# A hybrid decoder layer on eight cores: loads and tail in another order, the high products of a pair's halves together, two norms summed with a matrix of ones

## The edit

- Loads: `mix_w` goes out at chunk 20 instead of 14, the sample's gating weights and `mix_b` at 24 instead of 20.
- Start of q: GpSimd makes the distances ahead of the previous block's power; v's gelu moves from the second kv pair to the first; the decode constants on VectorE move from the first kv pair to the second q pair.
- Products: where the two halves of a pair follow each other, TensorE does the high products of both and then the low products of both. ScalarE's copy into `w_hi` now waits for the high products of the chunk that held the buffer (`high_used`), not for all of that chunk.
- Norms 2 and 3: a 128x128 matrix of ones (a broadcast column) times the squares gives the sum of all features in every partition at once, 130 columns. VectorE scales it and adds epsilon, GpSimd takes the power over 128x130, and the result stands in `rstd_b`; the matmuls that spread it are gone. For norm 2 the factor that was multiplied in afterwards goes into the scale.
- Tail: the last pair's last two chunks are taken tile by tile, so that the first output tile is complete before the second begins. The residual is added by VectorE from PSUM, ScalarE no longer takes out the low sums of this pair, and each of its two tiles is squared alone. The sums of squares all come behind the last products. The final multiply and the store go in three parts (4, 2 and 2 tiles), the second store from ScalarE's queue.

```diff
--- before
+++ after
...
 RAW, RING = 8, 8
+Y_PARTS = (slice(0, KH), slice(KH, KT - 2), slice(KT - 2, KT))
...
             "gain_ready", "x_16_ready", "xp_16_ready", "a_16_ready", "b_16_ready", "h_16_ready", "x2_16_ready", "r_16_ready"))
-        low_out, added = sem("low_out"), sem("added")
+        low_out, added, high_used = sem("low_out"), sem("added"), sem("high_used")
+        tile_summed, last_y_ready = sem("tile_summed"), sem("last_y_ready")
         x_squared, x_g_ready, prev_ss, prev_var, prev_rstd = (sem(n) for n in ("x_squared", "x_g_ready", "prev_ss", "prev_var", "prev_rstd"))
...
                     sp.dma_start(nsink[:, :], sinks.to_broadcast([P, H])).then_inc(small_in, 16)
-                if c == 14:
+                if c == 20:
                     sp.dma_start(mix_w[:, :, :], sgu_t).then_inc(mix_w_in, 16)
-                if c == 20:
+                if c == 24:
                     sp.dma_start(w00[:, :], sgu_w00.to_broadcast([P, KT])).then_inc(sgu_in, 16)
...
                     sp.dma_start(sgu_v_out, sgu_v_col[:, :]).then_inc(stored, 16)
-            for half in range(2):
-                sp.wait_ge(y_done, half + 1)
-                ks = slice(half * KH, (half + 1) * KH)
-                sp.dma_start(y_out[:, ks, :], y[:, ks, :]).then_inc(stored, 16)
-            sp.wait_ge(stored, 6 * 16)
+            for n in (0, 2):
+                sp.wait_ge(y_done, n + 1)
+                sp.dma_start(y_out[:, Y_PARTS[n], :], y[:, Y_PARTS[n], :]).then_inc(stored, 16)
+            sp.wait_ge(stored, 7 * 16)
...
                 if m >= RING:
-                    act.wait_ge(chunk_used, SPLIT[m - RING] + 1)
+                    act.wait_ge(high_used, m - RING + 1)
                 copy(w_hi[:, m % RING], raw[:, m % RAW], W_SCALE).then_inc(hi_ready, 1)
...
-                if p in WHOLE_PAIRS:
+                if p in WHOLE_PAIRS or p == NPAIR - 1:
                     return
...
             def first_half(p):
-                if p == FIRST["kv"] + 1:
+                if p == FIRST["kv"]:
...
                     nc.scalar.activation(sq_2[:, tiles(p), :], x2[:, tiles(p), :], ACT.Square).then_inc(squared[2], 1)
-                if stage == "down":
+                if p == NPAIR - 1:
+                    for n in range(2):
+                        act.wait_ge(last_y_ready, n + 1)
+                        nc.scalar.activation(sq[:, KT - 2 + n, :], y[:, KT - 2 + n, :], ACT.Square).then_inc(squared[3], 1)
+                elif stage == "down":
                     act.wait_ge(y_ready, j + 1)
...
                     high_inner(FIRST["down"] - FIRST["up"] - 3 + CHUNKS[c][1])
+            act.wait_ge(y_done, 2)
+            act.dma_start(y_out[:, Y_PARTS[1], :], y[:, Y_PARTS[1], :]).then_inc(stored, 16)
...
                 to_16(xp_16[:, :, :], xp_hi[:, :, :]).then_inc(xp_16_ready, 1)
+            def wide_variance(n, scale):
+                dve.wait_ge(ss_ready, ss_count(n))
+                ts(rstd_b[:, :], spread_of(B_STAT), scale / D, scale * EPS, ALU.mult, ALU.add).then_inc(var_ready, 1)
...
                     return
+                highs_ = ps[:, slot(p):slot(p) + 2, 0:TT]
+                if p == NPAIR - 1:
+                    for n in range(2):
+                        dve.wait_ge(tile_summed, n + 1)
+                        chain.link(tt(low_sums[:, p % LOWS, n, :], ps[:, slot(p) + n, TT:2 * TT], x2[:, KT - 2 + n, :], ALU.add))
+                        tt(y[:, KT - 2 + n, :], highs_[:, n, :], low_sums[:, p % LOWS, n, :], ALU.add).then_inc(last_y_ready, 1)
+                    return
                 dve.wait_ge(low_out, lows_upto(p))
-                highs_ = ps[:, slot(p):slot(p) + 2, 0:TT]
                 if stage in ("oa", "ob"):
...
                 if p == NORM_2[0]:
-                    variance(2, B_STAT)
+                    wide_variance(2, 1.0 / X_SCALE)
             def first_half(p):
-                if p == FIRST["kv"]:
+                if p == FIRST["q"] + 1:
...
                     to_16(b_16[:, :, S0:TT], b_cat[:, :, 0, S0:TT]).then_inc(dec_16_ready, 1)
-                if p == NORM_2[1]:
-                    dve.wait_ge(added, FIRST["oa"])
-                    keep_spread(2, B_STAT, X_SCALE ** 0.5)
...
                     tt(t_, t_, h_a[:, tiles(p), :], ALU.add).then_inc(h_ready, 1)
-                if stage == "down":
-                    tt(y[:, tiles(p), :], y[:, tiles(p), :], x2[:, tiles(p), :], ALU.add).then_inc(y_ready, 1)
...
                     add(p)
-                if p in AWAITED or p is not None and STAGE_OF[p] == "ob":
+                if p in AWAITED[:-1] or p is not None and STAGE_OF[p] == "ob":
                     sum_up(p)
...
-            variance(3, B_STAT)
+            wide_variance(3, 1.0)
             dve.wait_ge(y_scaled, D // CW)
-            dve.wait_ge(spread_done, ss_count(3))
-            for half in range(2):
-                ks = slice(half * KH, (half + 1) * KH)
-                tt(y[:, ks, :], y[:, ks, :], spread_of(B_STAT).unsqueeze(1).to_broadcast([P, KH, TT]), ALU.mult).then_inc(y_done, 1)
+            dve.wait_ge(rstd_b_ready, 3)
+            for ks in Y_PARTS:
+                tt(y[:, ks, :], y[:, ks, :], rstd_b[:, :].unsqueeze(1).to_broadcast([P, ks.stop - ks.start, TT]),
+                   ALU.mult).then_inc(y_done, 1)
...
+            def wide_rsqrt(n):
+                pool.wait_ge(var_ready, ss_count(n))
+                nc.gpsimd.tensor_tensor(rstd_b[:, :], rstd_b[:, :], mhalf[:, 0:1].to_broadcast([P, TT]), ALU.pow).then_inc(rstd_b_ready, 1)
             rsqrt(0)
...
                 if p == NORM_1[0]:
+                    distances()
                     pool.wait_ge(prev_var, 1)
                     nc.gpsimd.tensor_tensor(rstd[:, 0, 2:3], var[:, 0, 2:3], mhalf[:, 2:3], ALU.pow).then_inc(prev_rstd, 1)
-                    distances()
                 if p == FIRST["q"] + 2:
...
                 if p == NORM_2[0]:
-                    rsqrt(2)
+                    wide_rsqrt(2)
...
                     gather_squares(3, sq, j)
-                    pool.wait_ge(squared[3], j + 1)
+                    pool.wait_ge(squared[3], j + 1 if p < NPAIR - 1 else j + 2)
                     two(y[:, tiles(p), :], y[:, tiles(p), :], gain[:, GF, tiles(p)].unsqueeze(2).to_broadcast([P, 2, TT]),
...
                     split_inner(n - 3)
-            rsqrt(3)
+            wide_rsqrt(3)
...
                         last = mm(ps[0:rows, bank + col % 2, col:col + 1], src[:, k, :], ones[:, :], start=(k == 0), stop=(k == stop))
+                if stop in ks:
+                    last.then_inc(ss_ready, 1)
+            def wide_sums(squares, ks, stop):
+                for k in ks:
+                    last = mm(ps[:, B_STAT, P:P + TT], ones[:, :].to_broadcast([P, P]), squares[:, k, :], start=(k == 0), stop=(k == stop))
                 if stop in ks:
...
                     pe.wait_ge(sq_ready[2], 1)
-                    sums(2, sq_2, B_STAT, (0,), 0)
-                if p == NORM_2[1]:
-                    spread(2, B_STAT)
+                    wide_sums(sq_2, (0,), 0)
...
+            def last_two():
+                p, c0 = NPAIR - 1, NCHUNK - 2
+                for j in range(2):
+                    for c in (c0, c0 + 1):
+                        wait_high(pe, c)
+                        for i in range(KH):
+                            last = mm(ps[:, slot(p) + j, 0:2 * TT], w_hi[:, SPLIT.index(c) % RING, i, j * P:(j + 1) * P],
+                                      r_cat[:, CHUNKS[c][1] * KH + i, :, :].rearrange("p a t -> p (a t)"), start=False, stop=False)
+                    for c in (c0, c0 + 1):
+                        pe.wait_ge(lo_ready, split_upto(c))
+                        for i in range(KH):
+                            last = mm(ps[:, slot(p) + j, 0:TT], w_lo[:, SPLIT.index(c) % RING, i, j * P:(j + 1) * P],
+                                      r_16[:, CHUNKS[c][1] * KH + i, :], start=False, stop=(c > c0 and i == KH - 1))
+                    last.then_inc(tile_summed, 1)
             pe.wait_ge(const_ready, 1)
...
                 sums(0, x_sq, B_STAT, (half * KH, half * KH + 1), KH + 1)
-            for c, (p, half) in enumerate(CHUNKS):
+            def high_part(c):
+                p, half = CHUNKS[c]
                 if half == 0:
...
                         pe.wait_ge(added, before_in_slot(p) + 1)
-                if c == NCHUNK - 1:
-                    pe.wait_ge(sq_ready[3], 1)
-                    sums(3, sq, B_STAT, (0, 1), KT - 1)
                 if c in WHOLE:
                     whole(c)
-                    continue
+                    return
                 wait_high(pe, c)
                 ring = SPLIT.index(c) % RING
-                end = LAST_CHUNK[p] == c
-                x_, x16 = operand[STAGE_OF[p]], operand_16[STAGE_OF[p]]
+                x_ = operand[STAGE_OF[p]]
...
                     for j in range(2):
-                        mm(ps[:, slot(p) + j, 0:2 * TT], w_hi[:, ring, i, j * P:(j + 1) * P],
```

(27 more changed lines are left out.)

## What the kernel has to compute

```python
xn = rmsnorm(x, ln1_g)
u, v, q, k, va, ga, gb = split(xn @ w_in)            # 1024 -> 5632
u, v = gelu(u), gelu(v)
a = u * (tril(sgu_w[g]) @ rmsnorm(v, sgu_norm_g) + sgu_b[g])   # chunks of 128, 8 groups
b = sink_attend(q, k, va, ...)                       # 16 heads, 4 kv heads, window 128, ALiBi
h = sigmoid(ga) * (a @ w_oa) + sigmoid(gb) * (b @ w_ob)
x2 = x + h @ w_out
y = x2 + relu(rmsnorm(x2, ln2_g) @ w_up) ** 2 @ w_down
out = rmsnorm(y, lnf_g)                              # x * rsqrt(mean(x * x) + 1e-6) * g
```

## The kernel as it stood

| | before |
|---|---|
| median of 3 runs | 269.07 us (269.0 to 269.5) |
| profiled execution: its own time | 268.29 us |
| profiled execution: span of the slowest core | 266.6 us (cores 263.5 to 266.6) |
| busy: TensorE / VectorE / ScalarE / GpSimd | 242.3 / 223.7 / 196.6 / 76.8 us |
| loads and stores | 73.07 MB, mean 274 GB/s |
| chain that ended last: TensorE / DMA / ScalarE / VectorE / GpSimd | 31% / 26% / 16% / 11% / 3% |

### One profiled run, no edit

The page is one execution under the profiler, slowest core; times in us unless marked ns, Lnnn a source line. Parts: engine busy times, 40 slices in busy tenths (PEclk is TensorE's granted clock), DMA queues, the critical chain, the costliest instruction groups (busy, mean ns, idle before and its releaser), DMA issues.

```text
span 266.6 us, 6193 instructions; the slowest of 8 cores (263.5 to 266.6 us)
## 1 busy us (share of the span) xinstructions
PE 242.3 (91%) x2394; PEld 225.5 (85%) x2394; DVE 223.7 (84%) x352; ACT 196.6 (74%) x322; POOL 76.8 (29%) x108
## 2 busy tenths in 40 slices
PE   0989896998999988999999999999999999999952
PEld 0988795897997877888998899999998999999941
DVE  2488969886999779989999658999999999979832
ACT  4168657593999999997865469869989979576710
POOL 3150082069000920026700012205632232044131
PEclk9999997999999999999999999999999999999996
DMA  6999999999779976799999984899999999999402
GB/s 165 307 323 345 325 344 258 331 340 302 239 227 243 267 258 178 245 285 302 316 322 336 341 308 172 230 288 325 336 318 280 311 319 306 291 329 312 162 0 80
DMA packets 21389, 73.07 MB, mean 274 GB/s; under 512 B 3024, under 2 KB 3408, under 8 KB 21360
## 3 DMA queue, kind: packets, MB, share of 16 engines
q1 hardware_dynamic: 21216, 72.66, 86.1%
q10 hardware_dynamic: 144, 0.02, 0.0%
HBM read 71.86 MB, written 1.06 MB: 274 GB/s over the span
## 4 chain that ended last, share of the span: by engine, by line
PE 31%; DMA 26%; ACT 16%; DVE 11%; issue 9%; POOL 3%; SPq 1%; DVEq 0%; POOLq 0%; ACTq 0%
DMA raw<-weights 23%; PE ps L1325 15%; PE ps L1332 7%; DVE w_lo L646 6%; ACT w_hi L445 6%; PE ps L1256 3%; DMA whole<-weights 3%; ACT prob L489 2%; ACT low_sums L445 2%; POOL mix_w L1027 1%; ACT prob L445 1%; PE ps L1173 1%; PE ps L1091 1%; DVE relu L757 1%; PE ps L1191 1%
## 5 line engine op out<-in xcount | busy, mean ns | idle before, releaser
L646 DVE SCALAR_TENSOR_TENSOR w_lo<-raw,w_hi 128x1024 f16<-128x1024 f32 x124 | 153.9, 1255 | 4.6 <-ACT w_hi L445 4.3
L445 ACT ACTIVATE w_hi<-raw 128x1024 fp32r<-128x1024 f32 x121 | 126.0, 1051 | 33.7 <-DMA raw<-weights 26.3
L1325 PE MATMUL ps<-x_cat,w_hi 128*128 128x260 f32 x544 | 83.1, 296 | 1.0 <-ACT w_hi L445 0.7
L1325 PEld LDWEIGHTS ps<-x_cat,w_hi 128*128 128x128 f32 x544 | 70.2, 191 | 3.6 <-issue 2.4
L1332 PE MATMUL ps<-x,w_lo 128*128 128x130 f16 x544 | 43.1, 221 | 0.4 <-DVE w_lo L646 0.3
L1325 PE MATMUL ps<-r_cat,w_hi 128*128 128x260 f32 x256 | 38.5, 293 | 0.1
L1332 PEld LDWEIGHTS ps<-x,w_lo 128*128 128x128 f16 x544 | 31.3, 98 | 4.4 <-DVE w_lo L646 1.2
L1325 PEld LDWEIGHTS ps<-r_cat,w_hi 128*128 128x128 f32 x256 | 32.5, 188 | 0.3 <-DVE tmp L730 0.3
L1000 POOL TENSOR_TENSOR r_cat<-relu,r_cat 128x260 fp32r<-128x260 f32 x16 | 17.7, 1112 | 31.5 <-ACT r_cat L445 31.4
L445 ACT ACTIVATE low_sums<-ps 128x260 f32<-128x260 f32 x50 | 18.6, 372 | 6.3 <-PE ps L1332 6.3
L1332 PE MATMUL ps<-r,w_lo 128*128 128x130 f16 x256 | 20.2, 221 | 0.0
(11 more groups left out here) (193 smaller groups left out, 322.2 us busy)
## 6 DMA issues: line engine op xcount, KB each, us to landing
raw<-weights SPq DMA_DIRECT2D x124, 512.0 KB, 8.2
whole<-weights SPq DMA_DIRECT2D x8, 512.0 KB, 10.4
x<-x_own SPq DMA_DIRECT2D x2, 260.0 KB, 3.9
y_out<-y SPq DMA_DIRECT2D x2, 260.0 KB, 2.2
xp<-x_prev SPq DMA_DIRECT2D x1, 512.0 KB, 12.1
mix_w<-sgu_t SPq DMA_DIRECT2D x1, 512.0 KB, 11.6
mix_b<-sgu_b SPq DMA_DIRECT2D x1, 512.0 KB, 14.5
kv_out<-kv SPq DMA_DIRECT2D x1, 260.0 KB, 6.2
```

The costliest lines, as they stand in the source:

```text
L445: return nc.scalar.activation(dst, src, ACT.Copy, scale=scale)
L646: stt(out=w_lo[:, m % RING], in0=raw[:, m % RAW], scalar=W_SCALE, in1=w_hi[:, m % RING].bitcast(F32), op0=ALU.mult, op1=ALU.subtract).then ...
L1325: mm(ps[:, slot(p) + j, 0:2 * TT], w_hi[:, ring, i, j * P:(j + 1) * P], x_[:, k, :, :].rearrange("p a t -> p (a t)"), start=(k == 0), stop ...
```

## Measured

New time over old: 1.1105, so slower.

| | before | after |
|---|---|---|
| median | 269.29 us (10 runs) | 299.13 us (9 runs) |
| ratio | | 1.1105, 95% interval 1.105 to 1.1159 |
| span of the profiled execution, slowest core | 266.6 us | 295.9 us |
| busy: TensorE / VectorE / ScalarE / GpSimd | 242.3 / 223.7 / 196.6 / 76.8 us | 239.3 / 221.7 / 196.4 / 123.5 us |
| mean load and store rate | 274 GB/s | 247 GB/s |

The kernel became 11% slower, 30 us. TensorE, VectorE and ScalarE have nearly the same work (3 us less at most); GpSimd has 47 us more.

The account below looks back on a forecast made before the run. Weight loads and TensorE were taken as nearly gapless between about 15 and 60 us, with TensorE pausing at q's start and the tail. 2.5 + 1.8 - 0.3 + 0.3 = 4.3 us off 269.07 gave 264.8 us, range 261.5 to 268.5.

Parts of the forecast that it names:

- the price of the power: Final chain in the tail: power over 130 columns between 0.7 and 13.6 us, taken as 3 us, near the geometric middle.
- the upper bound: Power over 130 columns at 0.1 us for each column: 13.6 us.
- the strongest way to slower: Tail: power at 0.1 us a column, final chain 15.7 us instead of 4.82, kernel near 275.4 us; slower overall 0.15.
- The wait at the start of q: Start of q: TensorE's 2.55 us idle for v's squares should go through earlier distances and gelu; 2.5 us saved.
- The sums behind the last products: Tail: moving the sums of squares behind the last products removes 0.78 us of sums and 1.03 us idle, saving 1.8 us.
- The chain without the power: Tail, after the products: two half-width adds, a half-width square, one matmul and the variance, about 2.1 us.
- The store in three parts: End of the kernel: the smaller last store gives back about 0.3 us.
- pairing the high products changes little: Products of paired halves: doing the high products together should change little; no term in the sum.

## Afterwards

### Why the prediction was wrong

**The main cause.** The power on GpSimd over 130 columns takes 21.1 to 22.1 us, where over two columns it took 0.70 us: (21.10 - 0.70) / 128 = 0.16 us for each further column on average. The kernel pays it twice. In norm 3 it stands bare at the end, and the stretch from the last products to the final multiply grew from 4.82 to 23.16 us. In norm 2 VectorE waits 14.4 us for it ahead of the first relu, TensorE 11.06 us for VectorE, and the first sixteen high products after that run at a granted clock of 0.50. With both norms put back and everything else left as changed the kernel was 0.7% faster than before (ratio 0.9931); with norm 2 alone wide it was 1.0416 of before, and the whole change 1.1105. So norm 2's power costs 13.1 us, and 18.5 us remain for norm 3's, whose stretch at the end is 19.6 us longer than with two columns (23.16 against 3.54 us). With a multiplication in place of the power, in the same instruction, it took 0.40 us and the kernel 264.4 us.

**The step that failed: the price of the power.** The prediction put the power over 130 columns between 0.7 and 13.6 us and took 3 us. Measured were 21.1 us at the end and 22.1 us in the middle of the kernel, above even the upper bound. The larger error is the middle: no row spoke for a price that hardly grows with the columns, and with the upper bound the prediction's own sum gave 275.4 us, slower and not faster. The smaller error is the slope. The 0.1 us a column came from a single further column (1.53 us for one, up to 1.64 us for two), rounded down; 128 further columns at that price make 13.5 us. Both times hold some 0.9 us that the same instruction lacks elsewhere. On core 6 of the kernel before one column took 0.56 us, against 0.70 us for two (ns; start in us):

```profile
L1018 POOL TENSOR_TENSOR rstd<-var,mhalf x1: 563/563/563, 32.9 to 32.9; 128x1 f32<-128x1 f32 x1
```

That is 0.14 us a column, or an estimate of 18 us for 130 columns: nearer, and still below what was measured. The prediction did name a dear power as the strongest way to slower, with the right mechanism and the wrong size, and left 0.15 for all slower outcomes together.

The Trainium skill's page GPSIMD Engine Reference (section 3.1, Elementwise — side-by-side cycle accounting) gives a two-input elementwise operation about 2.6 cycles an element at 1.2 GHz, an estimate of 0.28 us for 130 columns. The multiplication's 0.40 us is 0.12 us above that estimate; the power's 21.1 us is some 75 times it, so here the measurement decides, and this rate can't be carried over to a power.

**The step that was left out: norm 2.** The prediction priced the wide power at the end alone. The same 22 us stood in the middle of the kernel, where the products could run about 13 us ahead of it and no further, because the sums in PSUM are taken out by the engine that waits. That was 13.1 us on its own: TensorE's idle 11.06 us, and 2.1 us more in the products right behind it, at the lower clock (3.83 and 1.51 us in place of 2.17 and 1.09 us), make up about that.

**The wait at the start of q: removed, its gain of 2.5 us not shown.** TensorE's wait for v's squares (2.55 us on the slowest core, 1.9 to 2.9 us over the cores) is gone from the trace. What led to it was misread in part: the prediction had ScalarE's low sums wait for VectorE, but between 34 and 44 us ScalarE waited for weight loads alone, 3.1 us in four waits, and v's gelu stood behind these chunks in its order. Much of the gain came back a little later: at the product with mix_w, where before TensorE waited 2.0 us at most, on most cores for GpSimd's mask of mix_w, it now waits 1.9 to 3.2 us for ScalarE's normalised v. This wait was 2.6 to 4.3 us in the kernel with the norms put back. A lead behind it can't be told from the difference between executions. Four of the kernels are the same up to the last product with a whole float32 chunk, and the cores' median reached it at 164.1 us (the whole change), 165.0 us (a multiplication in place of the power), 166.5 us (both norms put back) and 167.05 us (norm 2 alone wide; these two on the other chip); the kernel before reached it at 166.05 us in its one trace.

**The sums behind the last products: right, but not all of it kept.** The 1.8 us of idle time and sums in front of the last products went away (1.8 us on the slowest core; the idle part, 1.03 us there, was shorter on the others). In their place TensorE waits up to 0.9 us for VectorE's low part of the last chunk (up to 1.3 us with the norms put back), since the first tile now needs the low parts of both chunks.

**The chain without the power: right.** Adds, square, one matmul and variance were put at 2.1 us; the trace has 2.06 us.

**The store in three parts: wrong in sign.** It was to give back 0.3 us. From the first final multiply to the end of the span the cores' median went from 3.9 to 4.5 us. The last 130 KB took 3.0 us from issue to landing on core 7, 2.2 to 3.4 us over the cores, though two stores of 260 KB took 2.1 to 2.3 us each before (DMA issues of the kernel after, core 7, then of before, core 5; KB each, us to landing):

```profile
y_out<-y SPq DMA_DIRECT2D x1, 260.0 KB, 2.4
y_out<-y ACTq DMA_DIRECT2D x1, 130.0 KB, 2.5
y_out<-y SPq DMA_DIRECT2D x1, 130.0 KB, 3.0
```
```profile
y_out<-y SPq DMA_DIRECT2D x2, 260.0 KB, 2.2
```

The Trainium skill (DMA: Bandwidth & Descriptors, Issuing engines are not separate DMA queues) says that transfers started by several engines interleave on the same 16 DMA engines, so that a second issuing engine saves only issue time. The trace agrees in that the second queue brought no faster landing: on core 7 the two parts of 130 KB, issued from ScalarE's and SyncE's queues within a microsecond, took 2.5 and 3.0 us, and the store of twice the size 2.4 us. What exactly delayed them wasn't tried.

**Still open.** How the 1.9 us that the rest is worth divides between the loads, the paired products and the tail wasn't measured one by one, so that pairing the high products changes little, as was predicted, is neither shown nor refuted. Why the same GpSimd instruction takes 0.9 us longer in some places wasn't tried either.

### What to carry to other kernels

Before a scalar chain is widened to "spare the spread", price the function on the engine that will do it, at the width it will have: two columns at 0.70 us, or one column more, say little of 130, which took 21.1 us. As long as no row shows the wide price, a price proportional to the columns has to stand in the sum, and not in a rival. The cheap form here is the one with few columns and two small matmuls to spread the result, 3.54 us for the whole chain from products to multiply. And where the same operation stands in two places of the diff, both are priced: one that is hidden for two columns stalled the middle of the kernel for 130.

### What the runs showed of the hardware

- GpSimd's power, over 128 partitions, took 0.56 to 0.59 us for one column, 0.69 to 0.72 us for two and 21.10 us for 130 (without the 0.9 us of the next point), so some 0.1 us for the second column and 0.16 us for each of the next 128 on average. A multiplication over 130 columns took 0.40 us.
- The same instruction took some 0.9 us longer at norm 2 than at norm 3, whatever it computed: 1.64 against 0.70 us for the power over two columns, 22.05 against 21.10 us over 130, 1.32 against 0.40 us for the multiplication. It isn't the first use of the wide power: with norm 2 put back, the one at norm 3 is the only wide power in the kernel, and it took 21.12 us. Nor did VectorE's work beside it matter beyond that: VectorE was busy for part of the 22.05 us and idle in the 21.10 us, and the multiplication shows the same difference.
- After 11.06 us of idle time TensorE was granted 0.50 of its clock, and sixteen high and sixteen low products took 3.83 and 1.51 us in place of 2.17 and 1.09 us: 2.1 us on top of the stall.
